# A fourth merge with its own loop body: most of the merged input is split inside it, and the first output panel waits for its own banks only

**Profiler page.** One profiled execution on the slowest core, in us unless ns is written; L12 is line 12 of the kernel. 1 busy time (PEld: TensorE's weight loads), 2 busy tenths in 40 slices (PEclk: granted clock), 3 DMA queues, 4 the chain that ended last, 5 costly groups with the idle time before them and its releaser, 6 DMA issues.

```text
span 1474.2 us, 21839 instructions
## 1 busy us (share of the span) xinstructions
PE 1379.4 (94%) x8910; PEld 1009.6 (68%) x8910; DVE 743.6 (50%) x1235; ACT 408.8 (28%) x428; POOL 0.2 (0%) x4
## 2 busy tenths in 40 slices
PE   5898998999999999999999799979999979999986
PEld 1365877788888989999999799954444433444433
DVE  4655266855666737676766666362242232222315
ACT  2343167554342224333333323100000000000001
POOL 0000000000000000000000000000000000000000
PEclk8899999999999999999999999879999999999999
DMA  9979555665563378766777665309999999999992
GB/s 364 422 317 390 201 228 210 231 233 227 209 241 105 115 315 344 276 256 260 273 273 276 250 263 178 136 38 423 420 421 421 422 419 420 422 420 421 422 421 102
DMA packets 59570, 434.20 MB, mean 295 GB/s; under 512 B 6624, under 2 KB 6688, under 8 KB 7456
## 3 DMA queue, kind: packets, MB, share of 16 engines
q1 hardware_dynamic: 58176, 421.55, 72.0%
q10 hardware_dynamic: 1312, 11.50, 1.9%
HBM read 430.93 MB, written 2.10 MB: 294 GB/s over the span
## 4 chain that ended last, share of the span: by engine, by line
PE 67%; DMA 8%; DVE 3%; issue 1%; ACT 1%; SPq 0%; DVEq 0%; ACTq 0%
PE ps L428 66%; DMA ring<-w_exp 7%; DMA lru_m<-w_exp 2%; DVE kvx L1802 1%; PE ps L650 0%; DVE spec L1758 0%; DVE kvx L1830 0%; ACT proj_r L1212 0%; ACT arena_r L1139 0%; PE ps L784 0%; PE ps L451 0%; ACT arena L1208 0%; DVE ring_r L1558 0%; SPq L386 0%; PE ps L882 0%
## 5 line engine op out<-in xcount | busy, mean ns | idle before, releaser
L428 PE MATMUL ps<-norm_x_r,ring_r 128*128 128x256 f32 x1408 | 406.9, 289 | 15.7 <-DVE spec_r L1588 7.8
L428 PEld LDWEIGHTS ps<-norm_x_r,ring_r 128*128 128x128 f32 x1408 | 273.0, 194 | 20.3 <-issue 11.5
L428 PE MATMUL ps<-norm_x_r,arena_r 128*128 128x256 f32 (+1 forms) x1120 | 236.2, 290 | 0.0
L428 PEld LDWEIGHTS ps<-norm_x_r,arena_r 128*128 128x128 f32 x1120 | 184.6, 193 | 2.4
L1558 DVE TENSOR_TENSOR ring_r<-ring,arena_r 128x2048 fp32r<-128x2048 f32 x52 | 118.9, 2290 | 118.5 <-ACT arena_r L1139 96.6
L428 PE MATMUL ps<-norm_x_r,spare_r 128*128 128x256 f32 x736 | 139.9, 283 | 0.0
L1139 ACT ACTIVATE arena_r<-ring 128x2048 fp32r<-128x2048 f32 x42 | 80.2, 1913 | 152.8 <-PE ps L428 145.5
L428 PE MATMUL ps<-ring,arena 128*64 128x512 f32 x512 | 116.0, 597 | 5.8 <-ACT arena L1208 5.2
L428 PEld LDWEIGHTS ps<-norm_x_r,spare_r 128*128 128x128 f32 x736 | 117.0, 192 | 0.6 <-issue 0.5
L428 PE MATMUL ps<-arena_r,proj_r 128*128 128x256 f32 (+1 forms) x576 | 108.0, 296 | 4.8 <-DVE kvx L1802 4.8
L428 PEld LDWEIGHTS ps<-arena_r,proj_r 128*128 128x128 f32 x576 | 85.5, 191 | 27.3 <-issue 19.5
(11 more groups left out here) (291 smaller groups left out, 2124.3 us busy)
## 6 DMA issues: line engine op xcount, KB each, us to landing
ring<-w_exp SPq DMA_DIRECT2D x128, 1024.0 KB, 22.0
ring<-w_in SPq DMA_DIRECT2D x80, 1024.0 KB, 4.9
ring<-w_ada SPq DMA_DIRECT2D x72, 1024.0 KB, 9.8
norm_x<-w_exp SPq DMA_DIRECT2D x32, 1024.0 KB, 19.7
ring<-w_br SPq DMA_DIRECT2D x16, 1024.0 KB, 4.8
ring<-w_out SPq DMA_DIRECT2D x16, 1024.0 KB, 4.8
con<-w_exp SPq DMA_DIRECT2D x16, 1024.0 KB, 20.6
lru_m<-w_exp SPq DMA_DIRECT2D x16, 1024.0 KB, 22.6
```

What stands on the lines that cost most here:

```text
L428: return pe.matmul(o, l, r, start=start, stop=stop, **kw)
```

**Old kernel.**

| | us |
|---|---|
| median of 3 runs | 1478.05 (1475.43 to 1478.34) |
| the profiled execution's own time | 1476.01 |
| its span in the trace | 1474.2 |
| TensorE (PE) busy in the span | 1379.4 |
| VectorE (DVE) busy | 743.6 |
| ScalarE (ACT) busy | 408.8 |
| granted clock of TensorE, mean | 0.97 |

**Computes.**

```python
def merge_branches(o_att, o_hy, o_lru, gate_logits, w_a, w_h, w_l, w_o):
    g = jax.nn.sigmoid(gate_logits).reshape(gate_logits.shape[:-1] + (N_BRANCH, D_MODEL))
    m = g[..., 0, :] * (o_att @ w_a) + g[..., 1, :] * (o_hy @ w_h) + g[..., 2, :] * (o_lru @ w_l)
    return m @ w_o
...
        x_lat = x_lat + ml[2] * merge_branches(o_att, o_hy, o_lru, gate_l, *br_p)
```

**Change tried.** The fourth merge part is taken out of the hardware loop of ScalarE and VectorE and written out once more behind it. In this copy ScalarE makes three quarters of `m_hi` right after the split of chunk 15, and VectorE makes three quarters of `m_lo` after the first merge product of the part; the last quarter follows the last merge sum. On TensorE the first output panel (banks 0-3) waits for 11 merge products instead of 12, and the second panel (banks 4-7) for the twelfth.

```diff
@@ TensorE
-            pe.wait_ge(br_used, START + 12)
+            pe.wait_ge(br_used, START + 11)
             with pe.Fori(0, 2) as i:
                 for h in range(2):
+                    if h:
+                        pe.wait_ge(br_used, START + 12)
                     pe.wait_ge(out_used, i * (h + 1) + START)
                     hi, lo = lambda kt: m_hi[:, kt, :], lambda kt: m_lo[:, kt, :]
                     panel(4 * h, 4 * h, i * 8 + (52 + 4 * h), hi, lo, KT - 4, ready=lambda q: pe.wait_ge(operand_lo, 3 + q), spread=True)
@@ ScalarE
-            with act.Fori(1, 4) as n:
+            def merge_part(n, last=False):
                 turn0 = n * 2 + (T_LATER - 2)
                 for i in range(2, 18):
                     split(turn0, split_waits(i))
                     if i < 14 and i % 4 == 1:
                         act.wait_ge(br_used, n * 3 + (START - 3 + i // 4))
                         gate(turn0, i // 4 - 1, 2 * (i // 4 - 1))
-            for q in range(4):
-                if q == 3:
-                    act.wait_ge(merged, 4)
-                split_operand(m_hi[:, 4 * q:4 * q + 4, :], m_t[:, 4 * q:4 * q + 4, :])
+                    if last and i == 15:
+                        act.wait_ge(merged, 3)
+                        for q in range(3):
+                            split_operand(m_hi[:, 4 * q:4 * q + 4, :], m_t[:, 4 * q:4 * q + 4, :])
+
+            with act.Fori(1, 3) as n:
+                merge_part(n)
+            merge_part(3, last=True)
+            act.wait_ge(merged, 4)
+            split_operand(m_hi[:, 12:16, :], m_t[:, 12:16, :])
@@ VectorE
-            with dve.Fori(1, 4) as n:
+            def merge_part(n, last=False):
                 first = n * 16 - 12
                 turn = n * 2 + (T_LATER - 1)
...
                 merge(n, 0, turn, 6)
+                if last:
+                    for q in range(3):
+                        latent_operand(q)
                 split(first + 16, 0)
                 merge(n, 1, turn, 7)
                 split(first + 17, 1)
                 merge(n, 2, turn, 8)
+                if last:
+                    latent_operand(3)
                 mac_add(n * 2 + (A_MERGE + 1))
-            for q in range(4):
+
+            def latent_operand(q):
                 split_operand(3 + q, *(b[:, 4 * q:4 * q + 4, :] for b in (m_lo, m_t, m_hi)))
 
+            with dve.Fori(1, 3) as n:
+                merge_part(n)
+            merge_part(3, last=True)
```

**Effect.** Run time went down by 0.77%.

The kernel after takes 1465.53 us (median of 4 runs, 1464.61 to 1465.79), the kernel before 1478.19 us in the same set of runs (4 runs, 1475.43 to 1480.21). The ratio is 0.9923, with a 95% interval of 0.9907 to 0.9939: a gain of 9.0 to 13.7 us (ratio times 1478.19). The forecast gain of 9.6 us lies in that interval; the measured median lies 0.5 us under the forecast range (1466.0 to 1472.0).

The account below looks back on a forecast made before the run. The prediction took TensorE to set the time, with a 7.79 us pause after the fourth merge; 7.7 + 2.2 - 0.3 = 9.6 us gained gave likeliest 1468.4 us, range 1466.0 to 1472.0.

Parts of the forecast that it names:

- ScalarE's three copies and VectorE's three subtractions would fit into idle time: Fourth merge: moved copies (2.93 us) and subtractions (3.5 us) fit into 9.60 and 6.35 us of idle time, delaying nothing.
- about 7.7 us of pause would go away: Between fourth merge and output projection: the first panel begins where the small matmuls end, gaining about 7.7 us.
- The clock term: Behind the pause: matmuls run 4.8 us at half speed, losing about 2.2 us; without the pause, no fall.
- The 0.3 us set aside for the third output chunk: Output projection: its split needs ScalarE after the last merge sum, ending only just before TensorE asks; 0.3 us set against the gain.
- the last one: Rest of projection, router, experts: released by TensorE's own progress, so the whole gain of 9.6 us should reach the end.
- The forecast rival: Fourth merge: moved work or fetching longer code delays splits and merge products; about 1478 us, or 1480 (within 0.2% 0.03, slower 0.02).

**Why the prediction was right in its cause and short in its size.**

The kernel became 12.7 us faster (1478.19 to 1465.53 us), where 9.6 were forecast. The main cause is the one forecast: the time went with a pause of TensorE between the fourth merge and the output projection, and with the low clock behind it. Before, TensorE stood still for 7.79 us there and then ran some 4.8 us at a granted clock of 0.50 (1.2 GHz); after, it went on at once at 1.00 (2.4 GHz), and from the merge's last matmuls to the router's first it took 93.04 us instead of 103.08. With one wait that puts the pause back (8.97 us) and all moved work left where it was moved, this took 103.65 us, and the kernel 1475.94 us against 1477.15 for the kernel before, a ratio of 0.9992 (0.998 to 1.0004).

- That ScalarE's three copies and VectorE's three subtractions would fit into idle time held. They took 2.94 and 3.50 us, and 6.76 and 2.94 us of idle time were left behind them; the weight split behind them ended 1.3 us before the merge's last matmuls began, as it had.
- That about 7.7 us of pause would go away held: all of it went. Neither half of the change does this alone. With TensorE's relaxed waits alone the pause stayed at 7.80 us (ratio 0.999, 0.9975 to 1.0005); with the early splits alone it was 5.19 us and the kernel took 1472.69 us (0.9972, 0.996 to 0.9983). The code written out gave nothing (0.9997, 0.9981 to 1.0014).
- The clock term, forecast at 2.2 us, measured 2.11: with 60 matmuls whose result nobody reads put into the pause, the projection began as late as before but at full clock, and merge to router took 100.97 us, 2.11 less than 103.08. Before, the low clock lasted 4.83 us (from 847.73 to 852.56, where the matmuls' starts came closer); the starts were 0.213 us apart at 0.50 and 0.12 at 1.00, and 4.83 x (1 - 0.12 / 0.213) is 2.11 too. The Trainium skill, page "TensorE: Matmul & The Clock Gate", section "Terms", reckons the penalty as the time at low clock times one less the clock's share; as an estimate from that page, 4.8 us at 0.50 would cost 2.4 us. The measured 2.11 is a little less.
- The 0.3 us set aside for the third output chunk was not needed: TensorE waited for nothing between the merge and the router. The stretch became 10.04 us shorter, 7.93 by the earlier start of the first output matmul and 2.11 by the clock.
- The step that failed was the last one, that all work behind the projection's start follows TensorE's own progress and so passes the gain on unchanged. It gave the router's section no term. That section, from the start of its 48 small matmuls to its last group of transposes, was 26.38 us long before and 23.75 after, 2.63 us that the sum didn't have. In both kernels the clock falls during the router's small matmuls, 2.6 us behind their start before and 5.6 us after. The two stretches, 10.04 and 2.63 us, add up to 12.7, which is also the difference of the medians and would put the median under the forecast range. That the two agree so closely is partly luck: the two traced executions differ by 11.1 us (1474.2 and 1463.1), as 2.9 us more passed ahead of the merge's end and 1.4 us less behind the router.
- Why the fall comes early or late is open. The pause alone doesn't bring it: with the pause put back the 48 small matmuls still took 5.48 us, not 7.84. The moment at which they begin doesn't settle it either: with 2.9 us of other matmuls ahead of them they took 5.43 us, and begun at 944.69 us from the trace's start (the early splits alone) they took 5.42, while begun at 943.16 (TensorE's relaxed waits alone) they took 7.68 and at 945.20 (the code written out) 7.84. The early fall was seen in three kernels (before, TensorE's waits alone, code written out), the late one in five, one trace each. So whether these 2.6 us belong to the change or to chance of the traces isn't settled.
- The forecast rival, that the moved work or the longer code delays the fourth merge, did not occur: from the end of TensorE's last transposes ahead of the later merges to the merge's end it was 286.5 us in both traces (552.48 to 838.99, 555.41 to 841.92). The path to the end did hold transfers of expert weights behind the router, of 23.6 to 26.9 us each, which TensorE waited for; they did not take the gain back, as the stretch from the router's last transposes to the end was 505.8 us before and 504.4 after.

**What to carry to other kernels.**

When an engine pauses at a seam between stages, list everything the first operation behind it waits for, by buffer and by bank: here two waits, each enough to keep most of the pause, had to be relaxed together. Operands finished early can be prepared in the idle slots of the helper engines one stage ahead, once the buffer they overwrite has been read. Add to the length of a TensorE pause what the clock costs behind it, from the rows at low clock (here 7.8 us of pause, 2.1 us of clock). Compare traces by distances between events, and cover the whole span with them, so that a stretch that changed without being forecast shows.

**What the runs showed of the hardware that was not expected.**

- Matmuls whose result nobody reads made the kernel faster: 60 of them in the pause of 7.8 us kept the granted clock at 1.00 and shortened the next stretch by 2.11 us. The kernel took 1472.57 us against 1477.04 (ratio 0.998, 0.9966 to 0.9993); in its trace another 2.2 us were missing in the router, whose cause is open.
- The granted clock fell to 0.50 while TensorE was busy by its records, behind the start of a run of small matmuls (128x16), in every trace: 2.6 to 2.8 us behind it in three kernels and 5.0 to 5.7 us in five. The same 48 matmuls took 7.68 to 7.84 us in the three and 5.42 to 5.67 us in the five.
- The merge's last matmuls stood between 837.7 and 844.6 us from the start over the eight traces, although none of the changes acts on anything ahead of the fourth merge: 839.0 to 839.9 in the three kernels that keep this merge in its hardware loop, and 841.9 to 844.6 in four of the five that write it out, 837.7 in the fifth. With one trace each this shows no cause. The kernel before took 1471.3 to 1479.1 us over 28 runs, so one run of each kernel can misjudge a gain of 12.7 us by several us.
